# A hybrid decoder step on eight cores: the two products of the S5 left factor stay apart, and TensorE adds them in its accumulator

## The diff under test

The sum of the two products is no longer formed by GpSimd. The second product has a buffer of its own for each half (one of them split in two tiles, for room), and TensorE takes both: for W1 it multiplies each by the identity, for W2 each by the right factor, and adds the two in PSUM. The turn of W1 was a transpose and becomes a pair of f32 matmuls; W2 has two f32 matmuls in place of one. GpSimd also no longer waits for its own previous operation before the first product.

```diff
-        self.Lt2, self.R02 = [sb(n, [128, 4, 8, 16], F32) for n in ("Lt2", "R02")]
+        self.L2 = [[sb("L2", [128, 4, 8, 16], F32)]]
+        self.R02 = sb("R02", [128, 4, 8, 16], F32)
         ta0 = dict(W1=sb("W1a", [128, 8, 192], BF16))
+        self.L2.append([sb("L2a", [128, 2, 8, 16], F32)])
...
         self.x0 += [sb("x0_%d" % i, [128, D], F32) for i in range(2, 8)]
+        self.L2[1].append(sb("L2b", [128, 2, 8, 16], F32))
...
+    def left2(self, h, q):
+
+        t = self.m.L2[h]
+        return (t[q // 2][:, q % 2] if len(t) == 2 else t[0][:, q]).rearrange("p t c -> p (t c)")
+
     def pe_w1(self, e, w, g, h, b, before):
...
         for q in range(4):
-            ins = e.transpose(out=m.banks[b][:, q * 128:(q + 1) * 128], in_=m.Lt[h][:, q].rearrange("p t c -> p (t c)"), identity=m.identf[:])
+            out = m.banks[b][:, q * 128:(q + 1) * 128]
+            e.matmul(out, lhsT=m.Lt[h][:, q].rearrange("p t c -> p (t c)"), rhs=m.identf[:], start=True, stop=False)
+            ins = e.matmul(out, lhsT=self.left2(h, q), rhs=m.identf[:], start=False, stop=True)
...
     def pe_w2(self, e, w, g, h, b, before):
...
         for q in range(4):
-            ins = e.matmul(m.banks[b][:, q * 128:(q + 1) * 128], lhsT=m.Lt[h][:, q].rearrange("p t c -> p (t c)"), rhs=m.R0[h][:, q].rearrange("p t c -> p (t c)"), start=True, stop=True)
+            out, right = m.banks[b][:, q * 128:(q + 1) * 128], m.R0[h][:, q].rearrange("p t c -> p (t c)")
+            e.matmul(out, lhsT=m.Lt[h][:, q].rearrange("p t c -> p (t c)"), rhs=right, start=True, stop=False)
+            ins = e.matmul(out, lhsT=self.left2(h, q), rhs=right, start=False, stop=True)
...
         if g:
             w.wait_ge(*S["w1_made"].at((g - 1, h)))
             w.wait_ge(*S["w2_made"].at((g - 1, h)))
-        if g or h:
-            w.wait_ge(*S["lt_made"].last())
-        Lt = m.Lt[h]
-        e.tensor_tensor(out=Lt[:], in0=ins_b(m.BC[0][:, gs, :], 2, 8), in1=ins_b(m.rr[:, gs, :], 3, 16), op=ALU.mult).then_inc(*S["lt_made"].up())
-        e.tensor_tensor(out=m.Lt2[:], in0=ins_b(m.BC[1][:, gs, :], 2, 8), in1=ins_b(m.c2L[:, gs, :], 3, 16), op=ALU.mult).then_inc(*S["lt_made"].up())
-        w.wait_ge(*S["lt_made"].last())
-        e.tensor_tensor(out=Lt[:], in0=Lt[:], in1=m.Lt2[:], op=ALU.add).then_inc(*S["lt_made"].up((g, h)))
+        e.tensor_tensor(out=m.Lt[h][:], in0=ins_b(m.BC[0][:, gs, :], 2, 8), in1=ins_b(m.rr[:, gs, :], 3, 16), op=ALU.mult).then_inc(*S["lt_made"].up())
+        n = 4 // len(m.L2[h])
+        for i, t in enumerate(m.L2[h]):
+            part = slice(g * 8 + 4 * h + n * i, g * 8 + 4 * h + n * i + n)
+            e.tensor_tensor(out=t[:], in0=ins_b(m.BC[1][:, part, :], 2, 8), in1=ins_b(m.c2L[:, part, :], 3, 16), op=ALU.mult).then_inc(*S["lt_made"].up((g, h)))
```

## What the kernel has to compute

```python
def s5_mixer(u, h0_re, h0_im, a_re, a_im, log_dt, b_re, b_im, c_re, c_im, d_skip, w_glu):
    ...
    ab_re, ab_im, bb_re, bb_im = s5_discretize(a_re, a_im, log_dt, b_re, b_im)
    bu_re = jnp.einsum('blgc,gnc->blgn', uf, bb_re)
    bu_im = jnp.einsum('blgc,gnc->blgn', uf, bb_im)
    ...
    _, _, xr, xi = lax.associative_scan(_ssm_combine, (a_seq_re, a_seq_im, bu_re, bu_im), axis=1)
    y = (jnp.einsum('blgn,gcn->blgc', xr, c_re.astype(F32))
         - jnp.einsum('blgn,gcn->blgc', xi, c_im.astype(F32)))
    ...

def sqrelu_mlp(x, w_up, w_down):
    return jnp.square(jax.nn.relu(x @ w_up)) @ w_down
```

## Where the time went without the edit

| | us |
|---|---|
| median of 3 executions | 3282.67 |
| lowest, highest | 3279.46, 3364.22 |
| profiled execution, its own time | 3294.16 |
| its span on the slowest core (core 5) | 3292.6 |
| spans of all cores | 3242.0 to 3292.6 |

### One profiled run, no edit

The page is one execution under the profiler, slowest core; times in us unless marked ns, Lnnn a source line. Parts: engine busy times, 40 slices in busy tenths (PEclk is TensorE's granted clock), DMA queues, the critical chain, the costliest instruction groups (busy, mean ns, idle before and its releaser), DMA issues.

```text
span 3292.6 us, 48294 instructions; the slowest of 8 cores (3242.0 to 3292.6 us)
## 1 busy us (share of the span) xinstructions
PE 2812.8 (85%) x16451; PEld 1392.3 (42%) x16451; DVE 1319.2 (40%) x2552; ACT 1081.5 (33%) x1977; POOL 1028.8 (31%) x1162
## 2 busy tenths in 40 slices
PE   1355798778998789999987899999999999987899
PEld 1244344434544344444443344444444444433454
DVE  4787155524343343411124444443434344432301
ACT  3423331331313322222144352525253535333220
POOL 3454363524525253524140120304040403023140
PEclk9666899989999899999999999999999999998899
DMA  9978586868668696755453434435454545343343
GB/s 133 168 124 152 154 226 186 219 183 229 196 160 234 187 245 166 240 158 201 165 183 126 154 116 144 176 132 187 145 178 144 180 141 179 130 157 87 87 138 134
DMA packets 170602, 546.65 MB, mean 166 GB/s; under 512 B 25244, under 2 KB 93116, under 8 KB 127804
## 3 DMA queue, kind: packets, MB, share of 16 engines
q1 hardware_dynamic: 114476, 498.21, 46.5%
q0 software_dynamic: 51152, 45.09, 11.0%
q10 hardware_dynamic: 4736, 0.26, 0.2%
HBM read 539.26 MB, written 96.14 MB: 193 GB/s over the span
## 4 chain that ended last, share of the span: by engine, by line
PE 71%; DMA 10%; DVE 7%; issue 5%; ACT 4%; POOL 2%; SPq 2%; DVEq 0%; ACTq 0%; POOLq 0%
PE bank L1292 25%; PE bank L1282 22%; PE bank L1302 6%; PE bank L1313 5%; PE bank L1323 4%; DMA trb<-sTr 3%; DMA W<-wup 3%; DMA xst<-xp 2%; DVE Gs L1643 1%; PE bank L1351 1%; PE bank L1273 1%; PE bank L1363 1%; PE bank L2190 1%; ACT HN L1449 1%; DVE Hm L1652 1%
## 5 line engine op out<-in xcount | busy, mean ns | idle before, releaser
L1282 PE MATMUL bank<-XT,W 128*128 128x512 bf16 x4096 | 962.9, 389 | 49.6 <-DMA W<-wup 23.2
L1292 PE MATMUL bank<-W,Hh 128*128 128x512 bf16 x4096 | 947.4, 385 | 1.2 <-DVE HNt L1700 1.0
L1878 POOL TENSOR_TENSOR Hh<-Hh 128x512 bf16<-128x512 bf16 x512 | 540.6, 1058 | 839.1 <-ACT Hh L1509 838.0
L1282 PEld LDWEIGHTS bank<-XT,W 128*128 128x128 bf16 x4096 | 393.3, 100 | 511.2 <-issue 108.7
L1292 PEld LDWEIGHTS bank<-W,Hh 128*128 128x128 bf16 x4096 | 391.3, 99 | 456.9 <-issue 42.1
L1509 ACT ACTIVATE Hh<-bank 128x512 bf16<-128x512 f32 x512 | 306.1, 598 | 770.6 <-PE bank L1282 769.0
L1755 DVE TENSOR_TENSOR scf<-bank,bias 128x512 f32<-128x512 f32 x248 | 160.4, 685 | 324.8 <-PE bank L1351 320.4
L1568 ACT ACTIVATE exb<-scf 128x512 bf16<-128x512 f32 x248 | 152.1, 628 | 259.7 <-DVE scf L1755 170.0
L1302 PE MATMUL bank<-W,XTg 128*128 128x512 bf16 x1024 | 229.0, 386 | 7.2 <-DVE HNt L1700 3.9
L1643 DVE TENSOR_TENSOR_SCAN Gs<-tA,Gs,rho 128x64 f32<-128x64 f32 x512 | 211.1, 475 | 0.0
L1802 POOL TENSOR_SCALAR rstd<-ssq 128x4 f32<-128x4 f32 x24 | 5.5, 228 | 627.3 <-ACT HNt L1494 626.5
(11 more groups left out here) (348 smaller groups left out, 2920.1 us busy)
## 6 DMA issues: line engine op xcount, KB each, us to landing
W<-wup SPq DMA_DIRECT2D x128, 1024.0 KB, 6.6
W<-wdn SPq DMA_DIRECT2D x128, 1024.0 KB, 5.3
W<-wglu SPq DMA_DIRECT2D x32, 1024.0 KB, 7.2
W<-wkvq SPq DMA_DIRECT2D x27, 1024.0 KB, 5.2
wyb<-sWy SPq DMA_DIRECT2D x48, 384.0 KB, 8.4
wup<-w_up POOLq DMA_DIRECT2D x16, 1024.0 KB, 14.9
wdn<-w_down POOLq DMA_DIRECT2D x16, 1024.0 KB, 12.7
R<-xp SPq DMA_DIRECT2D x8, 2048.0 KB, 16.2
```

The source lines that it names most:

```text
L1282: ins = e.matmul(m.banks[b][:, 0:512], lhsT=W[:, kt, (ft % 4) * 128:(ft % 4 + 1) * 128], rhs=m.XT[:, kt, :], start=(kt == 0), stop=(kt == 7))
L1292: ins = e.matmul(m.banks[b][:, 0:512], lhsT=m.Hh[:, ft, r * 128:(r + 1) * 128], rhs=W[:, f, :], start=(ft == 0), stop=(ft == 31))
L1878: e.tensor_tensor(out=m.Hh[:, ft, :], in0=m.Hh[:, ft, :], in1=m.Hh[:, ft, :], op=ALU.mult).then_inc(*S["squared"].up((l, u, ft)))
```

## Expected

The prediction took VectorE to pace the table stage, about 220 us; -7 us in the blocks and +6 us in the setup made about -1 us on 3283, so 3281 us, range 3264 to 3301.

## On the chip

The edit hardly moved the run time (-0.36%).

The changed kernel takes 3272.3 us (median of 20 executions, 3283.0 before); the ratio is 0.9964 with a 95% interval of 0.9951 to 0.9978. It is faster by a third of a per cent, about 11 us. In some executions one die is granted a lower clock and the time is some per cent longer; the ratios leave these out.

The account below looks back on a forecast made before the run.

Parts of the forecast that it names:

- -7 us in the blocks: Table stage, some seven steady blocks: each gains 1 us net, -7 us together.
- VectorE paces the table stage, and TensorE's wait for the GpSimd sum is slack: Table stage: VectorE, 34.9 of 40 us busy, sets the pace; nearly none of TensorE's 119.9 us wait comes back.
- The sums cost VectorE 1 us in each half: Table stage blocks: beside a GpSimd sum the right factor's first product takes 1.68 us, alone 0.68; 2 us a block.
- Half of that 2 us a block is lost again, since W2 ends later: Steady blocks: W2 ends up to 2.8 us later in the first half; most expected back, net gain 1 us a block.
- The setup, in which the first three halves are made one after another, pays 6 us: Before the blocks: longer W1 and W2 cost about 5 us less 1.3 each, partly returned by fewer collisions; +6 us.
- TensorE would be almost 90% busy and might get the higher clock: Table stage: 10 us more TensorE work per block of some 27 us, from about half busy; gapless work may raise the clock.
- The way to the slower side (TensorE becomes the pacer, 3313 us): Table stage: TensorE at the low clock paces, VectorE waits for W2; 3 us a block, 10 us at the start.
- Nothing changes behind the stage: Kernel after the table stage: no change in time.

## Looking back

### Why the prediction was right in direction and range, and too small in size

The forecast was 3281 us with a range of 3264 to 3301, from 3283: nearly nothing, by a sum of -7 us in the blocks and +6 us in the setup. Measured were 3272.3 us, 10.7 us less. Nearly all of that is the block period of the table stage, 27.32 us before and 25.27 after: five periods give 9.7 us, and the stage ended 9.6 us sooner. The cause: GpSimd's sums held off VectorE operations that read two operands from SBUF, 1.01 us in the first half of each block and 1.04 us in the second, and these holds are gone, while TensorE's added work falls where it is not waited for.

That the blocks came out near the -7 us forecast is in part luck: the forecast took seven or so blocks at 1 us, and the traces have five with the steady period, at 2.05 us (1.9 on average, since some take 25.5 us).

**VectorE paces the table stage, and TensorE's wait for the GpSimd sum is slack: right about TensorE, and right about VectorE with an addition.** With TensorE's old amount of work put back into the changed kernel (the second product left out of the tables) the period was 25.24 us, and with its new amount of work put into the kernel before it was 27.36. Neither moved it by more than 0.05 us. VectorE's 34.9 of 40 us busy include the time that its operations are held off by GpSimd, and it is the end of these holds that sets the block: with only the second product split in the kernel before, GpSimd's product took 0.6 us longer and the period fell from 27.32 to 26.73 us (in four of five blocks).

**The sums cost VectorE 1 us in each half: right.** Changing only the first half of each block brought the period to 26.31 us, 1.01 less; the second half brought the other 1.04. In the first half the right factor's first product takes 0.66 us instead of 1.68 and everything behind it starts 1.0 us sooner, `du` (a GpSimd product over 1024 elements in the second half) too. In the second half the sum was the end of a run of GpSimd operations (`du`, product, product, sum) during which VectorE's `Hm` products could not finish: before and after, the second `Hm` product ended 0.55 us behind the run. With the sum put back in the changed kernel as an operation that nothing reads, the period went to 26.75 us and the stage ended at 299.8 us, against 300.1 before the change and 290.5 after; 1.7 us of the difference to the changed kernel lie ahead of the blocks.

**Half of that 2 us a block is lost again, since W2 ends later: wrong, and this is the term that was mis-sized.** It was put at 1 us net a block and was 2.05. VectorE did wait longer for W2 (45.4 us in all instead of 30.4), but that wait ended inside the GpSimd run that held off `Hm` anyway. In one block with TensorE's old work it waited 1.00 us and then stood 4.19 us in the first `Hm` product; in one of the changed kernel it waited 3.35 us and stood 1.85. The prediction named this effect ("collide less with what VectorE does afterwards") and then did not carry it through: the second `Hm` product ended 0.55 us behind the run, whatever stood in front.

**The setup, in which the first three halves are made one after another, pays 6 us: wrong by its whole size.** The first of the five steady blocks is marked by a GpSimd sum, `zb`; it came at 149.1 us before and 149.2 after. The TensorE work did cost, 7.0 us (142.2 with the old amount of work), but the sum's removal gave 6.9 back there; counted from the stage's first product, which does not start at the same time in all executions, these are 6.2 and 6.3 us. Part of what came back is that VectorE's two products of the right factor had run into GpSimd's work, 4.8 us before and 2.3 after; the kernel before and the kernel after:

```profile
74.80 3.14 DVE L1608 TENSOR_TENSOR R<-Ca,c1R 128x512 f32<-128x512 f32 x1
77.87 1.75 DVE L1609 TENSOR_TENSOR R<-Cb,c2R 128x512 f32<-128x512 f32 x1
```

```profile
76.14 0.85 DVE L1620 TENSOR_TENSOR R<-Ca,c1R 128x512 f32<-128x512 f32 x1
76.92 1.54 DVE L1621 TENSOR_TENSOR R<-Cb,c2R 128x512 f32<-128x512 f32 x1
```

**TensorE would be almost 90% busy and might get the higher clock: the clock rose, the busy share stayed lower.** It was busy 28.75 of 40 us, 72%, at a granted clock of 0.82 instead of 0.67; and where the higher level was reached (2.4 GHz) a pair of f32 records took 0.39 us instead of 0.63, less than was charged. With the doubled TensorE work alone the clock between 150 and 250 us rose to 0.76 from 0.66 and the block stayed at 27.36 us, so the clock is not where the gain comes from.

**The way to the slower side (TensorE becomes the pacer, 3313 us): did not happen.** In the blocks looked at, TensorE had ended the first half's W2 about 3 us before the GpSimd run ended.

**Nothing changes behind the stage: holds for the changed kernel within about 1 us, and is open for some experiments.** The time of the whole kernel fell 10.7 us and the stage's end 9.6. But with the sum kept unread, with the first half changed only, with TensorE's work doubled and with the second product unsplit, the mean span over the cores fell 5 to 7 us further than the stage end did, and not in the two kernels with TensorE's old work. At the first down product, near 490 us, that difference was not there yet. With the sum kept unread the stage ended as before the change, and the whole kernel still took 0.9963 of the time before, as much as the changed kernel (0.9964); so the whole time alone does not show where the gain comes from, and the periods and the stage's end in the traces do. The granted clock does not sort these kernels either: between 490 and 1600 us its mean over the cores was 0.963 before and 0.958 to 0.968 in them and the changed kernel. It was not isolated: whether busier tables on TensorE help something later, or the scatter of the long MLP part made it, stays open.

The Trainium skill, SBUF — State Buffer, section "Who interferes with whom", says: "A DVE instruction with two SBUF inputs contends with a GpSimd instruction that reads SBUF". The traces agree: the right factor's product (two SBUF operands) took 1.68 us beside a sum and 0.66 without, while `tA`, which reads PSUM and SBUF, took 0.68 us beside a sum. The same page's section "Summary: rules for kernel authors" has the second to issue fully blocked until the first one finishes; here `Hm`'s first product stayed open for 4.62 us, over `du` and two products of 2.18, 1.09 and 1.08 us, so the end of one GpSimd operation did not let it in. The measurement decides: waiting can go on over the start of further GpSimd operations.

### What to carry to other kernels

Where GpSimd and VectorE both read SBUF, find the run of GpSimd operations that ends last before a stretched VectorE operation. In this kernel a VectorE wait that ended inside that run cost nothing (3.35 us instead of 1.00, period 25.27 against 25.24), and the run's end set the time. An operation taken off GpSimd is then worth what it held off on VectorE (here 2.05 us a block, for two sums of 1.3 and 1.5 us), and the work that replaces it on an engine with slack can cost nothing, but price it again in the setup, where the steps follow each other and the same work took 7.0 us.

### What was not expected of the hardware

A VectorE operation that waits for GpSimd does not get in at the end of every GpSimd operation. In the five blocks of the kernel before, on all eight cores, `Hm`'s first product got through neither between `du` and the first product nor between the two products of 512 elements a partition that were issued back to back (40 of 40 times). It did get through where GpSimd stopped to wait for its own product (0.14 us between 219.08 and 219.22), and ended 0.56 us behind that product each time. In other kernels it got through behind the last operation of a run, and mostly between two operations of 256 elements. So with one product split in two GpSimd's work took longer and the blocks of the kernel before became faster (27.32 to 26.73 us).

The size of the operations is not the rule, though. With the product split, `Hm` did not get in between the two pieces in the fifth block of any core, and that block took 27.46 us. And in the setup of the kernel before, the sum of the right factor did get in between the same two products of 512 elements, on all eight cores:

```profile
108.73 1.50 POOL L1828 TENSOR_TENSOR Lt<-Ba,rr 128x512 f32<-128x512 f32 x1
109.42 1.36 DVE L1611 TENSOR_TENSOR R<-R,R 128x512 f32<-128x512 f32 x1
110.19 1.50 POOL L1829 TENSOR_TENSOR Lt<-Bb,c2L 128x512 f32<-128x512 f32 x1
```

The VectorE sum ended 0.55 us behind the first product, and the second took 1.50 us instead of 1.05. What lets VectorE in at the passage from one GpSimd operation to the next was not tried; it stays open.
